# Even joint stage: segments weighed last and the first root early; two-operation residual updates; gates and merging projections begun in the block before

### What does this kernel compute?

```python
def first_block(x, ...):
    for layer in range(DEPTH):
        x = x + 0.5 * _swiglu(_rmsnorm(x, ffn1_norm[layer]), ...)
        h = _rmsnorm(x, mix_norm[layer])
        if layer % 2 == 0:
            y_a = _ssd_mixer(...)   # chunked decay, normed by group of 256
            y_b = _s5_mixer(...)    # complex scan, y * sigmoid(gelu(y) @ w_glu + b)
            mixed = concatenate([y_a, y_b]) @ even_w_out
        else:
            mixed = concatenate([attention, pooling]) @ odd_w_out
        x = x + mixed
        x = x + 0.5 * _swiglu(_rmsnorm(x, ffn2_norm[layer]), ...)

def second_block(x, ...):
    h = x @ w_in                    # q, k, v of three groups, convolution, gates
    gates = sigmoid(h[..., QKV_COLS + 2 * CONV_CHANNELS:])
    y_attn = o @ w_attn_out         # dilated window attention
    y_conv = silu(layer_norm(conv(u))) @ w_conv_out
    x = layer_norm(alpha * x + (g_attn * y_attn + g_conv * y_conv) @ w_o)
    return layer_norm(alpha * x + swiglu_ffn(x))
```

### Which lines change?

In the joint stage of the even mixer (`states_and_heads`) the second weighing of a round moves behind `skip` and `add_input`, and the root of the first group's sum is taken by ScalarE there, between the third gelu and the fourth; the block that follows (`finish_halves`) takes only the second root. A residual update gives its new value straight to ScalarE, which multiplies by the gain while it rounds, and one VectorE operation multiplies and subtracts, one chunk later; the loops over the residual stages are unrolled. The gates and the merging projections are marked as begun: the first unit of the gates is put between the last steps of the window attention, two more behind them, and three units of the merging projections behind the gates. In the merge the weights are loaded ahead of the kept activations.

```diff
@@ -255,26 +255,33 @@
 ...
-    def begin_stage(self, pe, nxt, chunk_ready, bank_read, summed, summed_at=0):
 ...
-        for j, u in enumerate(nxt.units[:RAW - 1]):
+    def begin_stage(self, pe, nxt, chunk_ready, bank_read, summed=None, summed_at=0):
 ...
+        for j in range(RAW - 1):
+            self.begin_unit(pe, nxt, j, range(nxt.units[j].kc), bank_read, chunk_ready if j == 0 else None)
+            if summed and j == summed_at:
+                summed(pe)
 ...
+    def begin_unit(self, pe, nxt, j, chunks, bank_read=None, chunk_ready=None, first=True, last=True):
 ...
+        u = nxt.units[j]
+        if first:
             pe.wait_ge(self.lo_ready, nxt.base + j + 1)
             bank_read(pe, u.bank)
-            xh, xl = u.x
-            out = self.PS[:, u.bank, :]
-            for k in range(u.kc):
-                if j == 0:
-                    pe.wait_ge(chunk_ready, k + 1)
-                wh = self.wh[j % SPLIT][:, k * P:(k + 1) * P]
-                wl = self.wl[j % SPLIT][:, k * P:(k + 1) * P]
-                first, last = u.start and k == 0, u.stop and k == u.kc - 1
-                self.nc.tensor.matmul(out, wl, xh[:, u.k0 + k, :], start=first, stop=False)
-                self.nc.tensor.matmul(out, wh, xh[:, u.k0 + k, :], start=False, stop=False)
-                done = self.nc.tensor.matmul(out, wh, xl[:, u.k0 + k, :], start=False, stop=last)
+        xh, xl = u.x
+        out = self.PS[:, u.bank, :]
+        for n, k in enumerate(chunks):
+            if chunk_ready:
+                pe.wait_ge(chunk_ready, k + 1)
+            wh = self.wh[j % SPLIT][:, k * P:(k + 1) * P]
+            wl = self.wl[j % SPLIT][:, k * P:(k + 1) * P]
+            start = first and u.start and n == 0
+            stop = last and u.stop and n == len(chunks) - 1
+            self.nc.tensor.matmul(out, wl, xh[:, u.k0 + k, :], start=start, stop=False)
+            self.nc.tensor.matmul(out, wh, xh[:, u.k0 + k, :], start=False, stop=False)
+            done = self.nc.tensor.matmul(out, wh, xl[:, u.k0 + k, :], start=False, stop=stop)
+        if last:
             done.then_inc(self.unit_done, 1)
-            if j == summed_at:
-                summed(pe)
...
@@ -305,8 +313,8 @@
 ...
             read(0, 1)
+            read(0, 2)
             split(eng, st, 1, 1)
-            read(0, 2)
             read(0, 3)
...
@@ -444,29 +451,33 @@
 ...
         co.wait_units(dve, self.st, i, c)
-        x, ps = one(co.X, n), one(co.PS, self.banks + c)
+        x, ps = co.X[:, n, :], co.PS[:, self.banks + c, :]
         a, b = (x, ps) if self.beta == 1.0 else (ps, x)
 ...
         if self.split:
-            dve.wait_ge(self.bank_free, self.st.banks + n + 1)
-            if self.gain is None:
-                t = x
-            else:
-                t = self.T[:, c % 2]
-                v.tensor_scalar(t, x, co.cols[:, bass.ds(self.gain + n, 1)], None, ALU.mult).then_inc(self.gained, 1)
-            dve.wait_ge(self.rounded, n + 1)
-            v.tensor_sub(one(co.Hl, n), t, one(co.Hh, n).bitcast(F32)).then_inc(self.parted, 1)
+            if n > 0:
+                self.part(dve, n - 1)
+            if n == DC - 1:
+                self.part(dve, n)
 ...
+    def part(self, dve, n):
+        co, v = self.co, self.co.nc.vector
+        x, hi, lo = co.X[:, n, :], co.Hh[:, n, :].bitcast(F32), co.Hl[:, n, :]
+        dve.wait_ge(self.rounded, n + 1)
+        if self.gain is None:
+            v.tensor_sub(lo, x, hi).then_inc(self.parted, 1)
+        else:
+            k = self.gain + n
+            v.scalar_tensor_tensor(lo, x, co.cols[:, k:k + 1], hi, ALU.mult, ALU.subtract).then_inc(self.parted, 1)
 ...
         if self.split:
-            if self.gain is None:
-                act.wait_ge(self.bank_free, self.st.banks + n + 1)
-            else:
-                act.wait_ge(self.gained, n + 1)
-            t = one(co.X, n) if self.gain is None else self.T[:, c % 2]
-            co.nc.scalar.activation(one(co.Hh, n), t, ACT.Copy).then_inc(self.rounded, 1)
+            act.wait_ge(self.bank_free, self.st.banks + n + 1)
+            k = self.gain
+            scale = 1.0 if k is None else co.cols[:, k + n:k + n + 1]
+            co.nc.scalar.activation(co.Hh[:, n, :], co.X[:, n, :], ACT.Copy, scale=scale).then_inc(self.rounded, 1)
         if self.gain is not None:
...
@@ -832,13 +843,13 @@
 ...
         def _(act):
-            co.run(act, st, co.split_hi, lambda i, c: res.act(act, i, c),
+            co.run(act, st, co.split_hi, lambda i, c: res.act(act, i, c), unrolled=True,
                    middle=(lambda: res.scale.act(act)) if res.scale else None, ahead=st.begun)
 ...
             dve.sem_inc(res.bank_free, 4)
-            co.run(dve, st, co.split_lo, lambda i, c: res.dve(dve, i, c),
+            co.run(dve, st, co.split_lo, lambda i, c: res.dve(dve, i, c), unrolled=True,
                    middle=(lambda: res.scale.dve(dve)) if res.scale else None, ahead=st.begun)
...
@@ -1655,7 +1666,9 @@
 ...
                 pe.wait_ge(lower, 7 + c // 2)
-                mm(co.PS[:, 4 + c // 2, :], co.ones[:], SQ[:, c, :], start=c % 2 == 0, stop=c == 1)
+                m = mm(co.PS[:, 4 + c // 2, :], co.ones[:], SQ[:, c, :], start=c % 2 == 0, stop=c == 1)
+                if c == 1:
+                    m.then_inc(summed, 1)
             turn_outputs(3)
...
@@ -1707,9 +1720,17 @@
 ...
             square(2)
-            for c in range(4):
 ...
+            def gelu(c):
                 act.wait_ge(added, c + 1)
                 nc.scalar.activation(XC[:, 4 + c, :], Z[:, c, :], ACT.Gelu_apprx_tanh).then_inc(gelued, 1)
+            for c in range(3):
+                gelu(c)
+            k = cols["eps"]
+            act.wait_ge(summed, 1)
+            nc.scalar.activation(co.RS[:], co.PS[:, 4, :], ACT.Sqrt, bias=co.cols[:, k:k + 1],
+                                 scale=1.0 / 256).then_inc(rooted, 1)
+            gelu(3)
...
@@ -1781,10 +1802,10 @@
 ...
                 back(q)
-                weigh(2 * q + 1)
                 if q >= 1:
 ...
                     add_input(q - 1)
+                weigh(2 * q + 1)
             skip(3)
...
@@ -1836,11 +1857,10 @@
 ...
-            def root(g):
-                if g == 1:
-                    act.wait_ge(summed, 1)
+            def root():
+                act.wait_ge(summed, 1)
                 k = cols["eps"]
-                a.activation(R[:, g, :], co.PS[:, 4 + g, :], ACT.Sqrt, bias=co.cols[:, k:k + 1],
+                a.activation(R[1][:], co.PS[:, 5, :], ACT.Sqrt, bias=co.cols[:, k:k + 1],
                              scale=1.0 / 256).then_inc(rooted, 1)
...
@@ -1860,9 +1880,8 @@
 ...
                 round_g(c)
-            root(0)
             co.split_hi(act, st, 0, 2)
-            root(1)
+            root()
             co.split_hi(act, st, 0, 3)
...
@@ -1888,14 +1907,15 @@
 ...
             def norm(g):
-                dve.wait_ge(rooted, g + 1)
-                v.reciprocal(R[:, g, :], R[:, g, :]).then_inc(inverted, 1)
+                if g == 1:
+                    dve.wait_ge(rooted, 1)
+                v.reciprocal(R[g][:], R[g][:]).then_inc(inverted, 1)
                 dve.wait_ge(inverted, g + 1)
 ...
                         dve.wait_ge(squared, 1)
-                    v.scalar_tensor_tensor(Y[:, c, :], Y[:, c, :], co.cols[:, k:k + 1], R[:, g, :], ALU.mult,
+                    v.scalar_tensor_tensor(Y[:, c, :], Y[:, c, :], co.cols[:, k:k + 1], R[g][:], ALU.mult,
                                            ALU.mult).then_inc(normed, 1)
...
@@ -2353,13 +2373,22 @@
 ...
+            def score_read(pe, bank):
+                pe.wait_ge(masked, 2 * (n - 2 + bank // 2) + bank % 2 + 1)
             for k in range(n + 3):
 ...
                     turn(k - 2)
+                if k == n:
+                    co.begin_unit(pe, nxt, 0, range(0, 4), score_read, last=False)
+                if k == n + 1:
+                    co.begin_unit(pe, nxt, 0, range(4, 8), first=False)
                 if k >= 3:
                     weigh(k - 3)
+            for j in range(1, RAW - 1):
+                co.begin_unit(pe, nxt, j, range(8), score_read)
...
@@ -2385,6 +2414,8 @@
 ...
                     nc.scalar.activation(back(OH, c), out_of(c), ACT.Copy).then_inc(out_hi, 1)
+            for j in range(SPLIT, RAW):
+                co.split_hi(act, nxt, 0, j)
...
@@ -2551,7 +2584,7 @@
 ...
                                              ACT.Copy).then_inc(bank_free, 1)
-            co.run(act, st, co.split_hi, read, unrolled=True)
+            co.run(act, st, co.split_hi, read, unrolled=True, follow=False)
...
@@ -2625,16 +2658,21 @@
 ...
             def total(j):
-                if j == 0:
-                    for c in range(4):
-                        m = nc.tensor.matmul(co.PS[:, 4, :], co.ones[:], CV[:, c, :], start=c == 0, stop=c == 3)
-                    m.then_inc(summed, 1)
-                if j == 3:
+                if j == RAW:
                     for c in range(4):
 ...
```

(51 more changed lines are left out.)

### What did one profiled run look like?

One profiled execution on the slowest core, in us unless ns is written; L12 is line 12 of the kernel. 1 busy time (PEld: TensorE's weight loads), 2 busy tenths in 40 slices (PEclk: granted clock), 3 DMA queues, 4 the chain that ended last, 5 costly groups with the idle time before them and its releaser, 6 DMA issues. The chain is left out here.

```text
span 2876.4 us, 34224 instructions
## 1 busy us (share of the span) xinstructions
PE 2754.2 (96%) x12804; PEld 2216.2 (77%) x12804; DVE 1470.2 (51%) x1893; ACT 955.9 (33%) x1318; POOL 224.4 (8%) x221
## 2 busy tenths in 40 slices
PE   8999999789999999999989999999999999799997
PEld 6888877568888878888767788888888777588885
DVE  5676347755444344443475544423897435633324
ACT  5433223343332233222244333222324542423312
POOL 1001014100000000000210000000000000300003
PEclk9999999899999999999999999999999999999999
DMA  4334335232333223232311232333541133132321
GB/s 146 115 123 140 123 114 149 48 110 94 96 95 108 89 88 95 95 112 85 109 57 47 98 97 95 110 109 108 145 131 53 45 103 102 56 97 95 109 91 50
DMA packets 77277, 282.69 MB, mean 98 GB/s; under 512 B 10080, under 2 KB 10720, under 8 KB 76288
## 3 DMA queue, kind: packets, MB, share of 16 engines
q1 hardware_dynamic: 66240, 248.44, 26.6%
q0 software_dynamic: 6336, 26.70, 2.9%
q10 hardware_dynamic: 4608, 6.30, 1.0%
HBM read 261.21 MB, written 13.89 MB: 96 GB/s over the span
## 5 line engine op out<-in xcount | busy, mean ns | idle before, releaser
L181 DVE TENSOR_TENSOR wl<-raw,wh 128x1024 fp32r<-128x1024 f32 (+2 forms) x440 | 570.7, 1297 | 1036.7 <-ACT wh L175 1036.0
L227 PE MATMUL PS<-Hh,wl 128*128 128x512 f32 x2184 | 856.4, 392 | 24.9 <-DVE wl L181 17.8
L229 PE MATMUL PS<-Hl,wh 128*128 128x512 f32 x2184 | 850.9, 390 | 0.0
L228 PE MATMUL PS<-Hh,wh 128*128 128x512 f32 x2184 | 850.9, 390 | 0.0
L175 ACT ACTIVATE wh<-raw 128x1024 fp32r<-128x1024 f32 (+2 forms) x440 | 480.1, 1092 | 1051.2 <-PE PS L229 912.4
L227 PEld LDWEIGHTS PS<-Hh,wl 128*128 128x128 f32 x2184 | 410.5, 188 | 124.0 <-issue 28.5
L229 PEld LDWEIGHTS PS<-Hl,wh 128*128 128x128 f32 x2184 | 410.5, 188 | 85.6
L228 PEld LDWEIGHTS PS<-Hh,wh 128*128 128x128 f32 x2184 | 410.6, 188 | 85.0 <-issue 1.0
L229 PE MATMUL PS<-ffn_gl,wh 128*128 128x512 f32 x880 | 351.1, 399 | 0.0
L228 PE MATMUL PS<-ffn_gh,wh 128*128 128x512 f32 x880 | 346.8, 394 | 0.0
L227 PE MATMUL PS<-ffn_gh,wl 128*128 128x512 f32 x880 | 345.4, 393 | 0.0
(11 more groups left out here) (454 smaller groups left out, 2612.0 us busy)
## 6 DMA issues: line engine op xcount, KB each, us to landing
raw<-in_gu SPq DMA_DIRECT2D x220, 512.0 KB, 3.5
raw<-in_dn SPq DMA_DIRECT2D x80, 704.0 KB, 4.0
raw<-in_hin SPq DMA_DIRECT2D x44, 512.0 KB, 3.5
raw<-in_oin SPq DMA_DIRECT2D x16, 512.0 KB, 3.5
raw<-in_hin_gate SPq DMA_DIRECT2D x16, 512.0 KB, 3.5
X<-QKV ACTq DMA_DIRECT2D x96, 64.0 KB, 2.0
kept_x<-X POOLq DMA_DIRECT2D x16, 256.0 KB, 3.6
raw<-in_eout SPq DMA_DIRECT2D x8, 512.0 KB, 4.5
```

What stands on the lines that cost most here:

```text
L181: self.nc.vector.tensor_sub(self.wl[j % SPLIT][:, 0:kw], self.raw[j][:, 0:kw], self.wh[j % SPLIT][:, 0:kw].bitcast(F32)).then_inc(self.lo_ ...
L227: self.nc.tensor.matmul(out, wl, xh[:, u.k0 + k, :], start=first, stop=False)
L228: self.nc.tensor.matmul(out, wh, xh[:, u.k0 + k, :], start=False, stop=False)
L229: done = self.nc.tensor.matmul(out, wh, xl[:, u.k0 + k, :], start=False, stop=last)
```

### What were the times without the change?

| | |
|---|---|
| median of three runs | 2876.17 us (2875.93 to 2876.66) |
| profiled execution | 2878.59 us, span 2876.4 us |
| TensorE busy | 2754.2 us (96%) |
| VectorE busy | 1470.2 us (51%) |
| ScalarE busy | 955.9 us (33%) |
| GpSimd busy | 224.4 us (8%) |
| HBM read, written | 261.21 MB, 13.89 MB (96 GB/s) |

### What was predicted before the run?

TensorE, busy 96% of the span, was taken to set the time, leaving roughly 120 us idle plus lost clock. Terms 3.5 + 1.1 + 2.4 + 1.5 + 0.5 = 9.0 us gave 2867.2 us, range 2860.0 to 2876.0.

### What happened to the run time?

New time over old: 0.9968, so close to no change.

The changed kernel takes 2866.98 us (median of 7 runs, 2864.41 to 2870.15) against 2876.17 us: a ratio of 0.9968 with a 95% interval of 0.9958 to 0.9977, or 9.2 us less (6.6 to 12.1). Two executions among the later runs, of 5069.57 and 12412.62 us, were in the slow state and are in no ratio.

A forecast was written before the change was run, and what follows sets the result against it.

The forecast's parts named there:

- The joint stage was put at 3.5 us: Even mixer: second weighing behind the sum shortens each of three TensorE pauses by about 1.48 us, 4.4 at most; counted 3.5.
- the finish was put at 1.1 us: Even mixer's norms and gates: the early root on ScalarE removes VectorE's 1.1 us wait for the root; 1.1 us won.
- the residual update was put at 0.5 us: Residual updates: each chunk loses a VectorE operation of 0.49 us, but only a stage's last chunk can count; 0.5 us in all.
- "TensorE hardly waits for" the residual updates: Residual stages: TensorE is scarcely held up by these updates, so dropping a VectorE operation per chunk wins only 0.5 us.
- The gates, put at 2.4 us: Hybrid mixer: early units fill 3.35 us idle ahead of the gates; the late-starting load takes about 1 back; 2.4 us.
- the merge, put at 1.5 us: Ahead of merging projections: 1.67 and 0.43 us idle plus about 1.7 of clock, part returning as weight waits; 1.5 us.
- The slower outcome that the forecast allowed: Early starts only move the wait, clock 0.79 again, and the root delays the last gelu: about 2880 us; slower, chance 0.07.

### Why was the prediction right in its time and wrong in three of its terms?

**The time.** The forecast was 2867.2 us and the measured time 2866.98 us. That the sum hit is luck: three terms were wrong and cancelled. The joint stage was put at 3.5 us and gave 1.4, the finish was put at 1.1 us and gave nothing that a stage time shows, the residual update was put at 0.5 us and gave 4.3.

**The main cause of the measured gain** is the shorter residual update, with the early starts of about equal size beside it. The residual update of two operations, put alone into the old kernel, made it 4.3 us faster (ratio 0.9985, 0.9976 to 0.9995), and the output stage of the even mixer fell from 65.0 to 60.9 us. The early start of the gates and the merging projections gives about 4.1 us by the mean stage times: 2.5 us between window attention and gates, 1.6 us at the merge. With the early starts put back alone the kernel took 2873.11 us, 4.6 us above the changed one by the ratios. The weighing that moved gives another 1.4 us. The three make 9.8 us, inside the interval of 6.6 to 12.1 around the measured 9.2.

**The step that failed worst: "TensorE hardly waits for" the residual updates.** It was read from the waits: no long one named the residual. But VectorE does the residual updates and the low part of the next weights in one list, and a late split is named `wl`, whatever made VectorE late. In the even output stage, where a residual chunk comes with every unit of 24 matmuls, each chunk held VectorE for 2.5 us, 0.7 of them idle for ScalarE's rounding, and two pauses of 1.4 and 1.9 us for split weights followed. The changed kernel needs about 1.4 us per chunk, and the pauses are gone. With the subtraction moved back to its own chunk, still in two operations, one pause of 2.3 us came back and the stage took 63.2 us against 60.6; so the delay, which hides ScalarE's rounding, is worth 2.6 us of it. The order of the first reads is worth nothing (61.0 us with the old one). How the rest is shared between the dropped operation and the unrolled loops was not tried. In the output stage of the odd mixer, which is not begun and had no pause for split weights inside it, nothing moved: 44.9 us over the same 192 matmuls in the old kernel and in the changed one.

**The joint stage, put at 3.5 us.** The step that failed took about the length of a weighing, 1.48 us, off each of three pauses. It comes off once. From one sum to the next VectorE works without a wait, and both weighings of a round stand between two sums in either order. The windows from the first sum to the third, first in the old kernel, then in the changed one (length, busy time of PE, PEld, DVE, ACT, POOL, PEclk, DMA share, GB/s):

```profile
544.34:557.14 12.80, 10.90 (x116) 7.69 (x116) 12.43 (x20) 4.94 (x11) 0.00 (x0) 1.00 0.00 1
557.14:569.95 12.81, 6.27 (x94) 4.85 (x94) 12.43 (x21) 4.45 (x10) 0.00 (x0) 0.87 0.01 2
```

```profile
540.63:553.46 12.83, 11.09 (x117) 7.69 (x117) 12.45 (x21) 4.94 (x11) 0.00 (x0) 1.00 0.01 1
553.46:566.28 12.82, 7.48 (x97) 5.04 (x95) 12.44 (x21) 4.45 (x10) 0.00 (x0) 0.96 0.01 2
```

The first sum comes about one weighing earlier and the others with it, but no round is shorter. Two short pauses of TensorE for the sum went, 3.0 us in all, waits for ScalarE grew from 0.4 to 2.0 us, and the long pause went from 6.5 to 6.1 us. Between the same matmuls, from ahead of the first pause to the end of the long one, the changed kernel and four variants of it with the new order took 29.17 us, the old kernel and two with the old order 30.52 to 30.53: 1.36 us. The whole stage does not show it, as the granted clock moves the parts ahead of and behind these pauses by more. It took 67.5 us with the joint stage and the finish put back alone, 67.3 to 68.4 us with the new order, and 70.6 us in the profiled execution of the old kernel. There the 60 matmuls behind the long pause had a clock of 0.59 and took 6.75 us, where the kernel with the joint stage put back had 0.75 and took 5.34. The timed runs agree within their noise: that kernel took 2869.39 us, 2.6 us above the changed one by the ratios, with intervals that overlap.

**The finish, put at 1.1 us.** VectorE's wait of 1.15 us for the first root did go, and its reciprocal starts 1.4 us earlier; the finish is no shorter, 17.5 to 17.8 us in the traces with either root. The gain turned into another wait. VectorE's waits there (580 to 592 us), first in the changed kernel with the joint stage and the finish put back, then in the changed kernel:

```profile
DVE fin_r L1903 <- ACT fin_r L1854: 1.1, 1, 1.1
...
DVE wl L181 <- ACT wh L175: 0.3, 1, 0.3
```

```profile
...
DVE wl L181 <- ACT wh L175: 1.8, 1, 1.8
...
```

Behind the first norm VectorE has two splits; the second needs ScalarE's part, which waits until TensorE has used the tile. It begins at 590.5 us with the old root and 590.6 with the new, and the second reciprocal behind it is no earlier.

**The gates, put at 2.4 us, and the merge, put at 1.5 us,** were right in mechanism and near in size: 2.5 and 1.6 us by the mean stage times. The 2.5 holds some chance: over the last 263 matmuls of this stretch, which hold those that the early start moves, the gain is 1.6 us against two traces without it and 3.4 us against a third, whose clock fell to 0.79 behind the pause. The idle 3.35 us ahead of the gates are filled, and a pause of 1.1 us for the second body's weights came back, as the forecast had allowed. At the merge the pause of 2.1 us and the lower clock of 0.79 behind it went, and a pause of 1.4 us came. The slower outcome that the forecast allowed, where the wait only moves and the time goes to 2880 us, did not happen.

### What carries over to other kernels?

A wait names the last releaser, not the work that made it late: where one engine serves two streams, look at its timeline ahead of the late operation and count all that stands there, idle time for a third engine included. Before pricing a reorder, see whether the engine that is waited for works without a break from one release to the next; if it does, as VectorE did for 12.8 us per round here, work that is moved within the round comes off once and not at each pause. And a sum that comes out right is no proof of its terms: the stage times of a few kernels, each with one part undone, told which terms were real, and only once the stage was cut at the matmuls where the change acts.

### What did the runs show of the hardware that was not expected?

A stage with unchanged code can differ by 3 us between executions with the granted clock: the old joint stage took 70.6 us in one kernel and 67.5 and 68.3 in two others with the same waits of 9.5 us for the sum. Its 60 matmuls behind the long pause took 5.3 to 6.8 us in eight traces, at a granted clock of 0.75 to 0.59. A change of a few us is better read from several traces, between the matmuls where it acts, than from one pair of whole stages.

In the changed joint stage ScalarE switches to the root and back between two gelus:

```profile
573.70 1.67 ACT L1726 ACTIVATE XC<-ssd_z 128x512 f32<-128x512 f32 x3
575.39 1.28 ACT L1731 ACT_TABLE_LOAD   x1
576.68 0.69 ACT L1731 ACTIVATE RS<-PS,cols 128x512 f32<-128x512 f32 x1
577.39 1.28 ACT L1726 ACT_TABLE_LOAD   x1
```

Each switch costs 1.28 us and the neighbours stand 0.01 to 0.02 us from it; the detour fits into the wait for the last sum, of which 0.2 us are left. The Trainium skill's page "ScalarE: Activation LUTs" (What ACT_TABLE_LOAD costs) gives about 1.28 us for a load and about 1.38 us more for a drain at every switch to a different set. The trace agrees on the load; no such drain shows beside it here.
